# GpSimd's low halves of the output projection wait for a later stage of the attention

## What was changed

GpSimd no longer waits for the second `d_ready`. It waits for the second `o_free` (`sums(1)`, after head row 9), makes the low halves up to `UNIT_O + NHL`, that is of units 12, 13 and 14, then waits for the fourth `dg_ready` (`recip(3)`, the diagonal of the last group) and makes all others. No instruction that computes is added or taken away, and no other engine's list is touched.

```diff
             for _ in work:
                 rounds.up()
 
-            pool.wait_ge(d_ready, 2)
+            pool.wait_ge(o_free, 2)
+            weight_lows(UNIT_O + NHL)
+            pool.wait_ge(dg_ready, 4)
             weight_lows(NUNITS)
```

## The computation

```python
def reference(x, ...):
    h = rmsnorm(x, g_mix)
    q, c_raw, q_idx, k_idx, w_idx, u_pool = split(h @ w_in)
    a_out = dsa_attention(q, rmsnorm(c_raw, g_kv), q_idx, k_idx, w_idx, w_uk, w_uv)  # top 256 keys by the indexer
    b_out = multiscale_pool(u_pool, w_pool, pool_scale)
    x = x + concat(a_out, b_out) @ w_o                    # the output projection
    x = x + conv_glu_ffn(rmsnorm(x, g_ffn), w_up, conv_w, conv_b, w_down)
    return rmsnorm(x, g_final)
```

## Baseline

| | us |
|---|---|
| median of 3 runs | 617.31 (616.85 to 619.09) |
| the profiled execution, time | 618.94 |
| the same, span of its slowest core (core 5) | 617.2 |
| the same, spans of the others | 605.4 to 612.6 |
| busy on core 5: TensorE / VectorE / ScalarE / GpSimd | 539.7 / 462.8 / 325.5 / 122.5 |

### Profiler output for the unedited kernel

The page is one execution under the profiler, slowest core; times in us unless marked ns, Lnnn a source line. Parts: engine busy times, 40 slices in busy tenths (PEclk is TensorE's granted clock), DMA queues, the critical chain, the costliest instruction groups (busy, mean ns, idle before and its releaser), DMA issues.

```text
span 617.2 us, 10026 instructions; the slowest of 8 cores (605.4 to 617.2 us)
## 1 busy us (share of the span) xinstructions
PE 539.7 (87%) x3717; PEld 473.8 (77%) x3717; DVE 462.8 (75%) x1009; ACT 325.5 (53%) x588; POOL 122.5 (20%) x131
## 2 busy tenths in 40 slices
PE   3887999969959864799899998999999999999994
PEld 3887986547738642687678887999999999999993
DVE  3499688988997998798867765637677777777784
ACT  2364437866414764356446654636455555555544
POOL 1000000004415650004000002622233322333300
PEclk9998999989988995799999998789999999999998
DMA  7964021002202400002100001543465655656301
GB/s 236 274 232 134 1 102 34 1 36 70 69 35 70 171 1 1 1 1 60 44 1 1 1 1 36 161 139 122 168 194 182 191 164 192 202 176 187 119 1 69
DMA packets 18336, 59.85 MB, mean 97 GB/s; under 512 B 2800, under 2 KB 3696, under 8 KB 18160
## 3 DMA queue, kind: packets, MB, share of 16 engines
q1 hardware_dynamic: 18288, 59.22, 29.8%
HBM read 58.17 MB, written 1.05 MB: 96 GB/s over the span
## 4 chain that ended last, share of the span: by engine, by line
PE 61%; DVE 27%; ACT 5%; issue 3%; DMA 3%; SPq 1%; DVEq 0%; ACTq 0%
PE ps L592 10%; PE ps L594 10%; PE ps L593 10%; DVE junk L1532 6%; PE ps L976 3%; PE ps L975 3%; PE ps L974 3%; PE ps L859 3%; DMA xq<-in_xq 3%; PE ps L876 2%; PE ps L877 2%; PE ps L682 2%; PE ps L624 2%; DVE above L1550 2%; DVE prob L1762 2%
## 5 line engine op out<-in xcount | busy, mean ns | idle before, releaser
L624 PE MATMUL ps<-wckR,xraw 128*128 128x192 f32 x256 | 50.1, 355 | 17.8 <-DVE wckR L1376 10.7
L624 PEld LDWEIGHTS ps<-wckR,xraw 128*128 128x128 f32 x256 | 46.3, 209 | 18.1 <-issue 15.7
L876 PE MATMUL ps<-pt,cL 128*128 128x256 f32 x192 | 53.0, 309 | 7.4 <-DVE pt L1773 7.4
L1229 ACT ACTIVATE pt<-ps 128x512 fp32r<-128x512 f32 x48 | 28.7, 598 | 49.4 <-PE ps L859 49.4
L511 POOL TENSOR_TENSOR wL<-wraw,wH 128x1024 fp32r<-128x1024 f32 x13 | 31.4, 2429 | 105.1 <-DVE scB L1664 56.1
L765 PEld LDWEIGHTS ps<-junk,identB 128*128 128x128 bf16 x512 | 31.4, 100 | 23.5 <-DVE junk L1532 20.4
L877 PE MATMUL ps<-pt,cH 128*128 128x256 f32 x192 | 48.7, 287 | 0.0
L765 PE MATMUL ps<-junk,identB 128*128 128x128 bf16 x512 | 36.4, 224 | 13.3 <-DVE junk L1532 12.9
L1773 DVE TENSOR_TENSOR pt<-ps,pt 128x512 fp32r<-128x512 f32 x48 | 33.1, 689 | 17.5 <-ACT pt L1229 17.2
L511 POOL TENSOR_TENSOR wT<-rawK,wT 128x1024 fp32r<-128x1024 f32 x8 | 19.9, 2492 | 125.3 <-ACT wT L1019 94.2
L876 PEld LDWEIGHTS ps<-pt,cL 128*128 128x128 f32 x192 | 37.7, 197 | 8.8 <-DVE pt L1773 8.0
(11 more groups left out here) (378 smaller groups left out, 1729.7 us busy)
## 6 DMA issues: line engine op xcount, KB each, us to landing
rawK<-in_w_up SPq DMA_DIRECT2D x25, 512.0 KB, 4.5
wraw<-in_w_up SPq DMA_DIRECT2D x19, 512.0 KB, 4.4
xraw<-in_x_keys SPq DMA_DIRECT2D x16, 512.0 KB, 8.2
wraw<-in_w_in SPq DMA_DIRECT2D x12, 512.0 KB, 3.3
rawK<-in_w_down SPq DMA_DIRECT2D x12, 512.0 KB, 4.1
wraw<-in_w_down SPq DMA_DIRECT2D x10, 512.0 KB, 4.2
wraw<-in_w_o SPq DMA_DIRECT2D x4, 512.0 KB, 3.7
rawK<-in_w_o SPq DMA_DIRECT2D x4, 512.0 KB, 8.2
```

Source lines behind the costliest of these rows:

```text
L624: ins = T.matmul(key_bank(t), key_tokens(t)[:, k], wckR[:, k], start=(k == 0), stop=(k == KT - 1))
L876: T.matmul(out, cL[:, t], both, start=(t == 0), stop=False)
```

## A guess before measuring

Core 5 sets the time, and its dense FFN hands on TensorE's stall for the last diagonal. Stall 2.03 plus clock 1.14 gives 3.17 us, from median 617.31 to 614.1 us; range 609.8 to 616.6.

## Timing with the edit

Faster: a run takes 0.93% less time than it did.

| | us | ratio to the kernel before, 95% interval |
|---|---|---|
| before, 14 runs | 616.54 (612.29 to 619.09) | |
| changed, 14 runs | 611.88 (lowest 608.77) | |
| changed, the nine of them that the ratio uses | 610.76 | 0.9907 (0.9887 to 0.9927) |
| changed, the profiled execution: time, span | 611.3, 609.5 | |

The gain is 0.93% or 5.7 us. I had forecast 3.2 us, 614.1, inside a range of 609.8 to 616.6. A part of the distance in the absolute time is the starting point: I had worked from a median of three runs, 617.31, and over fourteen it is 616.54.

A forecast was written before the change was run, and what follows sets the result against it.

The forecast's parts named there:

- The diagonal: Last group's diagonal on VectorE (line 1781): 0.69 us instead of 2.72, no longer held by GpSimd's unit 15; gain 2.03 us.
- `oL` of group 1: VectorE instruction with two SBUF inputs, now meeting a low half: 1.9 us instead of 0.68, covered by idle time, cost 0.
- Moving units 12 to 14: Low halves leave head rows 6 and 7 and come behind the second `o_free`: gain 0, cost 0.
- Unit 15: Low half waits for the last diagonal, ending at 381.04, 0.9 us before TensorE's projection reads it: cost 0.
- From the diagonal to `out(3)`: Stretch from the last diagonal's start to `out(3)`: about 6.4 us in place of 9.6.
- My split of it: The 3.17 us gained by `out(3)`: 2.03 from the stall, 1.14 from the clock staying up.
- rival 2: Only the stall goes; the shorter idle times still bring the clock down: 2.03 us gained, 615.3 us; chance 0.17.
- rival 3: Moved low halves hold VectorE: `oL` of group 1 waits for all three, +2.8 us, 620.1 us; chance 0.05.
- rival 4: Another instruction than the diagonal meets unit 15, or the long diagonal had another cause: 617.3 us; chance 0.06.
- TensorE waiting 0.9 us for `oL`: Before `out(3)`, the chain through `oL` ends last, at 384.32, so TensorE waits some 0.9 us behind the projection.
- I leave it as it is: Core 5's second half-clock stretch, 394.9 to 405, costing 3.96 us, was assumed unchanged and left out of the sum.
- rival 1: The second half-clock stretch in the FFN goes as well: 7.13 us gained in all, 610.2 us; chance 0.27.

The follow-up runs named there:

- e2: Kernel before with only the first half: GpSimd waits for the second `o_free`, then makes all low halves, no wait for the last diagonal; ratio 0.9988.
- e7: Kernel before with 20 unused matmuls filling TensorE's 2.5 us wait for the long last diagonal; ratio 1.0023 to the kernel before.
- e1: The kernel before, unchanged, measured again against itself; ratio 0.9963, slowest core 613.2 us.
- e3: Kernel before with only the second half: units 12 to 14 stay behind the second `d_ready`, the others wait for the last diagonal; ratio 0.9901.
- e4: The changed kernel measured again, with no further edit; ratio 0.9898 to the kernel before.
- e5: Kernel before with 11 unused matmuls in TensorE's 1.2 us wait for the square of the first projected tile; ratio 0.9974 to the kernel before.
- e8: Changed kernel with GpSimd also waiting for the last `oL` before the low half of unit 16; ratio 0.9964 to the kernel before.

## Review

### Why the prediction was right, and where it was not

**Right, by its steps.** The diagonal: 0.69 us, as said. `oL` of group 1: 1.91 us, 1.9 said, with nothing behind it moved. Moving units 12 to 14: nothing in e2, 0 said. Unit 15: its low half ends at 380.12, 1.4 us before TensorE first reads it, 0.9 said. From the diagonal to `out(3)`: 6.53 us, 6.43 said; ScalarE's copy starts 1.17 us behind the matmul, not 1.06. The gain at that point is 3.07 us, 3.17 said, and it is handed on through the FFN: the median core moved from 609.5 to 610.1 down to 606.3 to 606.9, by about 3.1 us. My split of it holds too: 2.03 of stall, and 0.9 of clock by e7 (1.14 said). Rivals 2, 3 and 4 are out: the clock stayed up behind the 0.5 us of idle time, `oL` ended 1.2 us later and head row 10 no later, and it was the diagonal that met unit 15.

One size inside the sum was off and did no harm. I had TensorE waiting 0.9 us for `oL`, and it waits 0.3. The first two matmuls of the projection are 378.80 - 378.28 = 0.52 us apart and not the 0.119 that I took for all, so the projection ends later. The chain through `oL` still ends last, and the forecast hangs on that chain alone.

The rule of the Trainium skill (SBUF — State Buffer, § Who interferes with whom) held in each place that I read: of VectorE's instructions beside a low half, only those with both inputs in SBUF were held up (the diagonal 2.72 us for 0.69, `oL` 1.91 for 0.68), while `xq <- ps, xq`, with one input in PSUM, kept its 0.43 us. None was held for more than one GpSimd instruction.

**The step that failed** is "I leave it as it is", on the second stretch at half clock. I had it as one core's chance and gave its end a 27% chance as rival 1. It is a term of the sum, for the metric is the slowest of eight cores. In the three profiles of kernels whose last diagonal is long and whose waits are not filled (before, e1, e2) it is on 5 cores of 24, and the slowest core has it each time. Without the 3.9 us the slowest core would be 613.3 for 617.2, 611.3 for 612.1 and 611.5 for 615.4 us: 2.9 us on average. In the three profiles with a short diagonal (changed, e3, e4) it is on 2 cores of 24 and costs the slowest core 0, 0 and 610.6 - 608.8 = 1.8 us: 0.6 on average. 3.1 + 2.9 - 0.6 = 5.4 us, near the 5.7 measured.

Six profiles are few, but the spans of the cores in all runs go the same way. From the kernel before (59 runs, e1 with them) to the changed one (19 runs, e3 and e4 with them) the median core moves from 609.7 to 606.6 us and the slowest from 613.9 to 608.7: 3.1 and 5.2 us. So the slowest core lies 4.2 us above the median one before and 2.2 after, and 2.7 with the second wait filled (e5), which leaves the 3.1 us untouched. Of the 2.0 us that the slowest core gains beyond the others, the filling alone gives 1.5. So the result is my sum and, on average, about half of what rival 1 adds. The range held because rival 1 stood in it. The forecast itself had left the term out because the trace couldn't tell which core has the stretch; but for the slowest of eight it is enough that some core has it.

**What stays open.** Why fewer cores have the stretch after the change. It isn't that the first stretch is gone: e7 has none and eight cores with the second. It looks like the place of the waits in time, since shifts of 0.4 us (e8) and 0.9 us (e7) went with more of it and the 3 us of the change with less, but that is argued from few runs, no run varies the shift by itself, and in e8 no profile shows the stretch. Nor is the size of the extra gain sharp: 2.6 us by the first result, 2.0 by all runs together, and the same kernel twice differed by 2.1.

### What to carry to other kernels

Before a helper engine is given work beside VectorE, list VectorE's instructions there that take both inputs from SBUF, and let the helper wait for the last one on the critical path; one that meets idle time can stay. Where a wait is taken away from TensorE, count what follows until the clock is up again, not the wait alone. With eight cores and the slowest as the metric, a stall that hits one core in five at random is a cost of a good part of its size (here 3.9 us on 5 cores of 24 were worth 1.5 to 2.9 us): read it off all cores of several executions before calling it luck.

### What the runs showed of the hardware that I had not expected

Filling TensorE's 2.5 us wait (e7) gave 0.9 us back and lost more behind it: the clock stayed at 1.00 from 377 to 386 us on the slowest core, then fell to 0.50 for 9.9 us (391.7 to 401.6), and a stretch of this kind cost 2.6 us on three cores and 4.0 on five. And an unchanged kernel measured against itself over 7 and 13 runs came out at 0.9963 with an interval that leaves out 1, and which cores have the second stretch differed from one profile to the next (4 and 5, then 1, then 0 and 2).
